# Second recurrence of a two-block layer: the inverse of one group of tokens in the same turn as the state steps of the group before

## The diff under test

The loop has seventeen turns instead of sixteen groups. In turn i TensorE does the inverse of group i and the state steps of group i-1, in ten slots A to J. Each slot holds a phase of both, and behind it come two filler quarters; the first and the last turn have one a slot, and so has slot J of every third turn. ScalarE and VectorE have the same slots. The two key buffers are doubled, the finished inverse goes to a tile of its own, `XF`, the turned matrix goes to the upper half of banks 4 and 5, and the update of the state to the upper half of banks 0 and 1. The values of a group are loaded after the outputs of the group before. The diff is cut: the removed loops and most of the renaming are left out, so nearly all lines shown are new.

```diff
+    AaKs, BTs = (q4("AaK0", 52), q4("AaK1", 186)), (q4("BT0", 54), q4("BT1", 162))
+    XF = place8("XF", 80 + cc["chunk"][0] / 256)
+    rtmp = place("rtmp", 94, [P, T])
...
+    SLOTS = "ABCDEFGHIJ"
+
+    def turns(i, slot):
+
+        if slot not in SLOTS[:7] and i == NG:
+            return 0
+        return 1 if i in (0, NG) or (slot == "J" and i % 3 == 0) else 2
+
...
+    for i in range(NG + 1):
+        b, s_ = i, i - 1
+        it_, tau = divmod(b, 4)
+        inv, st, nx = b < NG, s_ >= 0, b + 1 < NG
+        late, last_, first_ = st and s_ % 4 >= 2, s_ % 4 == 3, st and s_ % 4 < 3
+        back, back2, bonus = inv and tau == 0 and it_ > 0, inv and tau == 1 and it_ > 0, inv and tau == 3
+        mm_order += [("n", b), ("pairs", b)] * inv + [("ap", s_, 0)] * st
+        mm_order += [("u", s_, 0)] * st + [("s1", b)] * inv
+        mm_order += [("ds", s_, 0)] * st + [("s2", b)] * inv
+        mm_order += [("ap", s_, 1)] * st + [("s3", b)] * inv + [("wa", b + 1)] * nx
+        mm_order += [("u", s_, 1)] * st + [("ya", b, 0)] * inv
+        mm_order += [("ds", s_, 1)] * first_ + [("ys", s_)] * late + [("yb", b, 0)] * inv
+        mm_order += [("y", s_)] * late + [("ya", b, 1)] * inv + [("bonus", it_)] * bonus
+        mm_order += [("yb", b, 1), ("tok", b)] * inv
+        mm_order += [("ya", b, 2)] * inv + [("ar", b)] * (inv and tau >= 2) + [("mean", it_ - 1)] * back
+        mm_order += [("yb", b, 2), ("av", b)] * inv + [("var", it_ - 1)] * back
...
+        def F(n=1):
+            for _ in range(n):
+                next(fill, None)
 
         def wa(g):
...
         def crossed(o, lo, left, right):
             for m in range(4):
...
                                                 right(q, 4 * h + m), start=True, stop=True)
             return last
 
+        def level_a(b, l):
+            pe.wait_ge(S("rw_dve"), vv("xl", b, l - 1) if l else vv("x3", b))
+            crossed(4, 0, iN, lambda q, m: iX[rows(q), m, :])
+            crossed(4, T, iX, lambda q, m: CT(7)[rows(q), :]).then_inc(S("rw_mm"), 1)
+            mm.here("ya", b, l)
+
+        def level_b(b, l):
+            pe.wait_ge(S("rw_act"), aa("x", b, l))
+            pe.wait_ge(S("rw_dve"), vv("y", b, l))
+            crossed(4, 0, iB, lambda q, m: iA[rows(q), m, :]).then_inc(S("rw_mm"), 1)
+            mm.here("yb", b, l)
+
+        def with_state(g, c):
+            pe.wait_ge(S("rw_mm"), mm("av", g))
+            pe.wait_ge(S("rw_dve"), vv("state", g, 0) if c else vv("state", g - 1, 1) if g % 4 else vv("s0", g // 4))
+            for m in range(4):
+                for h in range(2):
+                    last = nc.tensor.matmul(banks[2 + h][rows(c ^ h), m * CHUNK:(m + 1) * CHUNK], TmA[g % 2][rows(h), m, rows(c)],
+                                            stv(g, c)[rows(h), m, :], start=False, stop=True, skip_group_check=True)
+            last.then_inc(S("rw_mm"), 1)
+            mm.here("ap", g, c)
+
+        def solved(g, c):
+            pe.wait_ge(S("rw_act"), aa("rh", g, c))
+            pe.wait_ge(S("rw_dve"), vv("xl", g, 2))
+            for m in range(4):
+                for h in range(2):
+                    q, k = rows(c ^ h), 4 * h + m
+                    last = nc.tensor.matmul(banks[2 + h][q, T + m * CHUNK:T + (m + 1) * CHUNK], XF[q, k, :], RH[q, k, :],
+                                            start=True, stop=True)
+            last.then_inc(S("rw_mm"), 1)
+            mm.here("u", g, c)
+
+        def state_step(g, c):
+            o = lambda h, m: banks[c][rows(h), T + m * CHUNK:T + (m + 1) * CHUNK]
+            pe.wait_ge(S("rw_act"), aa("tok", g))
+            for m in range(4):
+                for h in range(2):
+                    q = rows(c ^ h)
+                    nc.tensor.matmul(o(h, m), TK[q, h, 1, m, :], Vtok[q, h, m, :], start=m == 0, stop=False, skip_group_check=True)
+            pe.wait_ge(S("rw_act"), aa("u", g, c))
+            for m in range(4):
+                for h in range(2):
+                    q = rows(c ^ h)
+                    last = nc.tensor.matmul(o(h, m), TK[q, h, 0, m, :], U_[q, 4 * h + m, :], start=False, stop=True,
+                                            skip_group_check=True)
+            last.then_inc(S("rw_mm"), 1)
+            mm.here("ds", g, c)
+
+        out_y = lambda h, c, m: banks[2 + c][rows(h), m * CHUNK:(m + 1) * CHUNK]
+
         pe.wait_ge(S("lora_ready"), 1)
         pe.wait_ge(S("kk_root"), WT)
         wa(0)
         pe.wait_ge(S("whole_ready"), 5)
...
+        F(4)
         v_turn(pe, WT - 1)
...
+        for i in range(NG + 1):
+            b, s_ = i, i - 1
+            it_, tau = divmod(b, 4)
+            inv, st, nx = b < NG, s_ >= 0, b + 1 < NG
+            late = st and s_ % 4 >= 2
+            back = inv and tau == 0 and it_ > 0
+            AT_, BT_, AaK = (t_[b % 2] for t_ in (TmA, BTs, AaKs))
+
+            if inv:
+                pe.wait_ge(S("rw_dve"), vv("tilde", b))
+                if b:
+                    pe.wait_ge(S("rw_dve"), vv("xl", b - 1, 2))
                 for m in range(4):
...
                     for h in range(2):
                         for c in range(2):
...
+                            last = nc.tensor.matmul(banks[4 + h][rows(c ^ h), m * CHUNK:(m + 1) * CHUNK], AT_[rows(h), m, rows(c)],
+                                                    BT_[rows(h), m, rows(c)], start=True, stop=True)
+                last.then_inc(S("rw_mm"), 1)
+                mm.here("n", b)
+                if s_ > 0 and (s_ - 1) % 4 < 3:
+                    pe.wait_ge(S("rw_dve"), vv("state", s_ - 1, 1))
+                if it_ and tau == 0:
+                    pe.wait_ge(S("rw_dve"), vv("bonus", it_ - 1))
+                if it_ and tau == 1:
+                    pe.wait_ge(S("rw_dve"), vv("varx", it_ - 1))
+                for k, left in enumerate((BT_, AaK)):
+                    for m in range(4):
+                        o = k * T + m * CHUNK
+                        for h in range(2):
+                            for c in range(2):
+                                last = nc.tensor.matmul(banks[h][rows(c ^ h), o:o + CHUNK], left[rows(h), m, rows(c)],
+                                                        AT_[rows(h), m, rows(c)], start=True, stop=True)
+                last.then_inc(S("rw_mm"), 1)
+                mm.here("pairs", b)
+            if st:
+                with_state(s_, 0)
+            F(turns(i, "A"))
+
+            if st:
+                solved(s_, 0)
+            if inv:
+                pe.wait_ge(S("rw_dve"), vv("a", b))
+                crossed(4, 0, iT, lambda q, m: iA[rows(q), m, :])
+                crossed(4, T, iA, lambda q, m: iT[rows(q), m, :]).then_inc(S("rw_mm"), 1)
+                mm.here("s1", b)
+            F(turns(i, "B"))
+
+            if inv:
+                pe.wait_ge(S("rw_dve"), vv("aak", b))
...
+            if st:
+                state_step(s_, 0)
+            if inv:
+                pe.wait_ge(S("rw_act"), aa("b2", b))
+                pe.wait_ge(S("rw_dve"), vv("x0", b))
+                crossed(4, 0, iB, lambda q, m: iX[rows(q), m, :] if m < 4 else iS[rows(q), m - 4, :])
+                crossed(4, T, iC, lambda q, m: iB[rows(q), m, :]).then_inc(S("rw_mm"), 1)
+                mm.here("s2", b)
+            F(turns(i, "C"))
+
+            if st:
+                with_state(s_, 1)
+            if inv:
+                pe.wait_ge(S("rw_dve"), vv("a4", b))
+                for m in range(8):
+                    for c in range(2):
+                        last = nc.tensor.matmul(b8(4)[rows(c), m, :], iT[rows(c), m, :], iX[rows(c), m, :], start=True, stop=True)
+                last.then_inc(S("rw_mm"), 1)
+                mm.here("s3", b)
+            if nx:
+                wa(b + 1)
+            F(turns(i, "D"))
+
+            if st:
+                solved(s_, 1)
+            if inv:
+                level_a(b, 0)
+            F(turns(i, "E"))
+
+            if st and s_ % 4 < 3:
+                if nx:
+                    pe.wait_ge(S("rw_act"), aa("sig", b + 1))
+                state_step(s_, 1)
+            if late:
+                pe.wait_ge(S("rw_act"), aa("u", s_, 1))
+                for k in range(2):
+                    for m in range(4):
+                        for h in range(2):
+                            last = nc.tensor.matmul(out_y(h, k, m), stv(s_, k)[rows(h), m, :], LcE[s_ % 2][rows(h), m, rows(k)],
+                                                    start=m == 0, stop=False, skip_group_check=True)
+                last.then_inc(S("rw_mm"), 1)
+                mm.here("ys", s_)
+            if inv:
+                level_b(b, 0)
+            F(turns(i, "F"))
+
+            if late:
+                pe.wait_ge(S("rw_dve"), vv("ar", s_))
+                pe.wait_ge(S("rw_mm"), mm("ys", s_))
+                for k, right in ((1, None), (0, U_)):
+                    for m in range(4):
+                        for h in range(2):
+                            for c in range(2):
```

(299 more changed lines are left out.)

287 lines of the change are left out of this document (65 added, 222 removed).

## The computation

```python
def wkv_scan(r, v, decay, k, a_in, b_in, s0, reverse):
    def step(S, inp):
        rt, vt, wt, kt, at, bt = inp
        sa = jnp.einsum('bhij,bhj->bhi', S, at)
        S = S * wt[:, :, None, :] + sa[..., None] * bt[:, :, None, :] + vt[..., None] * kt[:, :, None, :]
        return S, jnp.einsum('bhij,bhj->bhi', S, rt)
...
        y_c, s_ctx_end = wkv_scan(r_c, v_c, *dirs_c[d], s0, reverse=(d == 1))
        y_l, _ = wkv_scan(r_l, v_l, *dirs_l[d], s_ctx_end, reverse=(d == 1))
...
    g_na, g_pool, g_rw = jnp.split(jax.nn.sigmoid(keep(merge_logits)), N_BRANCH, axis=-1)
    merged = g_na * (b_na @ w_branch[0]) + g_pool * (b_pool @ w_branch[1]) + g_rw * (b_rw @ w_branch[2])
    out = merged @ w_out
```

## Baseline

| | |
|---|---|
| Time, median of 3 runs | 3522.66 us (3508.55 to 3524.37) |
| Span of the profiled execution | 3509.6 us; no other time of that execution is listed |
| TensorE matmul busy | 3348.3 us, 95% of the span |
| TensorE weight load busy | 3018.6 us, 86% |
| VectorE busy | 2167.6 us, 62% |
| ScalarE busy | 1570.8 us, 45% |
| TensorE share of the chain that ended last | 81% |

### One profiled run, no edit

The page is one execution under the profiler, slowest core; times in us unless marked ns, Lnnn a source line. Parts: engine busy times, 40 slices in busy tenths (PEclk is TensorE's granted clock), DMA queues, the critical chain, the costliest instruction groups (busy, mean ns, idle before and its releaser), DMA issues.

```text
span 3509.6 us, 82431 instructions
## 1 busy us (share of the span) xinstructions
PE 3348.3 (95%) x37052; PEld 3018.6 (86%) x37052; DVE 2167.6 (62%) x3328; ACT 1570.8 (45%) x2415; POOL 179.4 (5%) x254
## 2 busy tenths in 40 slices
PE   7999999899889999999999999999999999999988
PEld 7888988889868888888888888988889898888987
DVE  8555745556557888885646544355565665666565
ACT  5433433444434444444434444333554555545433
POOL 0000000000000000000001010001211011011010
PEclk9999999999989999999999999999999999999999
DMA  5544644665435555555553343434433333333364
GB/s 202 202 164 174 215 166 166 265 249 175 162 115 176 192 188 188 190 191 204 190 182 128 115 146 120 156 123 162 151 126 126 110 126 122 116 122 123 107 224 155
DMA packets 94400, 571.58 MB, mean 163 GB/s; under 512 B 12689, under 2 KB 20913, under 8 KB 32097
## 3 DMA queue, kind: packets, MB, share of 16 engines
q1 hardware_dynamic: 80496, 511.85, 41.5%
q0 software_dynamic: 13552, 54.46, 4.7%
HBM read 535.98 MB, written 30.28 MB: 161 GB/s over the span
## 4 chain that ended last, share of the span: by engine, by line
PE 81%; DVE 9%; ACT 5%; issue 2%; DMA 2%; POOL 0%; SPq 0%; DVEq 0%; ACTq 0%; POOLq 0%
PE banks L292 16%; PE banks L293 8%; PE banks L2170 4%; PE banks L1042 4%; PE banks L316 3%; PE banks L317 3%; PE banks L318 3%; PE banks L1043 3%; PE banks L1044 3%; PE banks L2379 3%; PE banks L2171 3%; PE banks L2172 3%; PE banks L279 3%; PE banks L280 3%; PE banks L281 3%
## 5 line engine op out<-in xcount | busy, mean ns | idle before, releaser
L259 DVE TENSOR_TENSOR w_lo<-ring,w_hi 128x2048 fp32r<-128x2048 f32 x274 | 629.4, 2297 | 422.6 <-ACT w_hi L253 422.5
L253 ACT CAST w_hi<-ring 128x2048 fp32r<-128x2048 f32 x274 | 522.7, 1908 | 230.1 <-PE banks L293 99.4
L292 PE MATMUL banks<-x_two,w_hi 128*128 128x512 f32 x1408 | 490.7, 393 | 0.0
L293 PE MATMUL banks<-x_two,w_lo 128*128 128x256 f32 x1408 | 395.2, 281 | 0.0
L1042 PE MATMUL banks<-x_two,w_hi 128*128 128x256 f32 x1152 | 347.4, 302 | 15.4 <-DVE w_lo L1109 15.2
L2226 DVE TENSOR_TENSOR w_lo<-ring,w_hi 128x512 fp32r<-128x512 f32 x316 | 216.1, 687 | 198.5 <-ACT w_hi L2183 198.0
L1043 PE MATMUL banks<-x_two,w_hi 128*128 128x256 f32 x1152 | 330.0, 286 | 0.0
L1044 PE MATMUL banks<-x_two,w_lo 128*128 128x256 f32 x1152 | 329.7, 286 | 0.0
L2170 PE MATMUL banks<-XK,w_hi 128*128 128x256 f32 x1024 | 316.2, 309 | 11.9 <-DVE w_lo L2226 11.9
L292 PEld LDWEIGHTS banks<-x_two,w_hi 128*128 128x128 f32 x1408 | 264.5, 188 | 58.2
L2171 PE MATMUL banks<-XK,w_hi 128*128 128x256 f32 x1024 | 289.4, 283 | 0.0
(11 more groups left out here) (570 smaller groups left out, 7757.3 us busy)
## 6 DMA issues: line engine op xcount, KB each, us to landing
ring<-in_w_up SPq DMA_DIRECT2D x88, 1024.0 KB, 4.8
ring<-in_w_dil SPq DMA_DIRECT2D x72, 1024.0 KB, 5.0
mod_ring<-in_w_mod SPq DMA_DIRECT2D x48, 1024.0 KB, 8.1
ring<-in_w_logit SPq DMA_DIRECT2D x48, 1024.0 KB, 5.0
ring<-in_w_down SPq DMA_DIRECT2D x44, 1024.0 KB, 4.8
ring<-in_w_delta SPq DMA_DIRECT2D x32, 1024.0 KB, 4.9
ring<-in_w_out SPq DMA_DIRECT2D x32, 1024.0 KB, 4.9
ring<-in_w_na SPq DMA_DIRECT2D x32, 1024.0 KB, 4.8
```

The costliest lines, as they stand in the source:

```text
L253: nc.scalar.copy(w_hi[:, s, 0:w], ring[:, s, 0:w]).then_inc(S("panel_hi"), 4)
L259: nc.vector.tensor_tensor(w_lo[:, s, 0:w], ring[:, s, 0:w], w_hi[:, s, 0:w].bitcast(F32), ALU.subtract).then_inc(S("panel_split"), 1)
L292: nc.tensor.matmul(out_ap, hi, both, start=first_, stop=False)
L293: return nc.tensor.matmul(out_ap[:, 0, :], lo, both[:, 0, :], start=False, stop=last_)
```

## On the chip

New time over old: 1.009, so slower.

The kernel takes 3548.5 us, median of 5 runs (3544.15 to 3560.85), against 3522.66 us before: a ratio of 1.009, 95% interval 1.0064 to 1.0116. By this ratio it is slower by near 0.9% (by the two medians alone, 0.7%), where 1.1% faster was forecast.

The account below looks back on a forecast made before the run. The prediction took TensorE to bound the recurrence, busy for 775.78 of 800 us. Its terms, -34 - 12 + 6 = -40 us from 3522.66, gave near 3484 us, range 3462 to 3508.

Parts of the forecast that it names:

- Fewer visits, 34 us: In the recurrence, TensorE visits small matmuls 167 times instead of 308; 141 fewer at 0.24 us each give 34 us.
- Half of the idle time gone, 12 us: In the recurrence, two quarters, near 2.9 us, cover each dependency, so half of TensorE's 24 us idle time goes: 12 us.
- The way to lose that it named: Last three slots of a turn: stacked VectorE work makes TensorE wait some 3 us or more per turn; 3530 us, slower 0.06.
- Nothing left to cover the close, 6 us: Last turn: one quarter a slot and no filler behind it for the closing mean and variance; 6 us put back.

## Afterwards

### Why the prediction was wrong

**The main cause.** TensorE's wait for filler panels rose from near 14 us to 69 us. Of these, 45 us lie in six of the sixteen turns, in which each panel began between the two quarters of a slot, and most of the rest in slots H to J of the others. A panel can start on TensorE when all its four quarters are split into halves, by ScalarE and then VectorE. These engines take their quarters of a slot behind the slot's group work, and that work starts only when TensorE has done the slot's small matmuls. If a panel begins at the head of the next slot, ScalarE and VectorE have two quarters and the next small matmuls for it, by estimate some 4 us (24 matmuls 0.12 us apart, and about 1 us); if it begins inside the slot, they have one quarter, near 1.45 us. In slot H of turn 4 ScalarE then still had 4.9 us ahead of the cast, a table load and five activations among it, and TensorE stood 4.7 us. With TensorE made to wait for no panel (its fillers multiplied a tile that stays in place) the kernel took 3501.99 us in place of 3548.5. Moving five spared quarters, so that nearly all panels begin at the head of a slot, took it from 3548.5 to 3511.75 us, and the panel waits from 69.0 to 31.3 us; moving them so that panels begin inside a slot in turns 2 to 15 took it to 3604.75 us, with 111.3 us of panel waits. Putting ScalarE's exponentials behind the casts in that one slot, and leaving the spared quarters where they were, took it to 3515.22 us, with 43.2 us.

**The order on ScalarE.** In the trace the cast waits behind the exponentials, and where it is put ahead of them it runs right behind the copy of TK. The Trainium skill states the rule behind this order in "PSUM — Partial Sum Buffer", section "Engine vs sequencer instructions": the queues of ScalarE and VectorE are strictly first in, first out. The traces agree. The table load among the exponentials takes 1.28 us in the trace. For it the Trainium skill, "ScalarE: Activation LUTs", section "What ACT_TABLE_LOAD costs", has about 1283 ns, and a drain of about 1380 ns beside it. The trace agrees with the first and shows no room for the second: the copy ahead of the load ends 0.02 us before it, and the next activation starts 0.01 us behind it.

**Fewer visits, 34 us: right in mechanism, a little small.** A visit is a stay of TensorE at small matmuls between two fillers. The prediction put 0.24 us, without any wait, at each and counted 141 fewer. From the first filler matmul to the last (closing panels that use the same lines included) the trace before has 312 visits and the trace after 169. What they cost is read best from the kernel before and the kernel after when the fillers of both multiply a tile that stays in place, so that TensorE waits for no panel: with the idle time taken out, this stretch lasts 888.7 us with 312 visits and 848.5 us with 169. So 143 visits fewer gave 40 us, 0.28 us each. In the kernel after, the stretch is 38 us longer than in the kernel before all the same. Its idle time rose from 38.5 to 96.6 us, by 58. Without idle time it is only 20 us shorter (868.3 against 888.3 us), not 40: it spends 65 us at half the clock, where it spends 27 when it waits for no panel, and by estimate half of these 38 us is what is missing. The sum, -40 + 58 + 20, is the 38 us. (The prediction's own terms, -34 - 12 + 6, give 3483 us and not 3484, which changes nothing.)

**Half of the idle time gone, 12 us: the step that failed.** The prediction started from 24 us of idle time in a window of 800 us, said that two quarters, near 2.9 us, now cover each dependency, and took off half. The idle time in that window became 79 us. The small phases stand ahead of both quarters; the fillers' own dependency, a panel's halves, does not have this cover, because its deadline can lie between the two. The prediction had named this wait as the largest of the old ones, 11.8 us, and then treated it like the others; in the same window it became 66.2 us. Nor did the small phases gain: their waits in the window are 12 us where they were 10, and 49 us once TensorE waits for no panel. That the single quarters of every third turn shift the panels against the slots can be counted in the diff: 8 + 10 + 20 + 20 + 19 = 77 quarters stand ahead of turn 4, which four does not divide, and no even number of quarters makes up for it.

**The way to lose that it named** was near in place and right only in part in mechanism. It put waits of 3 us a turn at the panels and at the next group's first product, from VectorE's work and the filler halves in the last three slots, for 3530 us, and gave a loss a chance of 0.06. The waits at these two came to over 4 us a turn, nearly all at panels; the first product waited 7.3 us in all, 6.3 of it once, in the first turn. That wait was there behind the other: with TensorE made to wait for no panel, the first product waited 18.5 us in 800. But where a panel begins in a slot, which decided the loss, was not named, and the largest waits stood behind ScalarE's work in slot H, not VectorE's.

**Nothing left to cover the close, 6 us: right in kind, but not in the sum.** The prediction put 6 us back because no filler is left behind the last mean and variance. TensorE waits 5.5 us for the last low half of the result (b_lo), where it waited 1.1, and 1.9 us for the squares; but the wait of 8.4 us for a full panel's split, which the kernel before had there, is gone. From the closing panels' first matmul to the end the kernel after is 5 us shorter.

**The clock.** The mean granted clock in 2500 to 3300 us fell from 1.00 to 0.97. It falls behind waits: in the kernel after it is still 1.00 over the 4.7 us of idle time shown, and half just behind (columns as for the windows above; the clock is the third number from the end):

```profile
2738.50:2743.20 4.70, 0.02 (x1) 0.00 (x0) 0.69 (x1) 4.67 (x8) 0.00 (x0) 1.00 0.00 0
2743.60:2745.50 1.90, 1.90 (x11) 1.90 (x10) 0.69 (x1) 1.03 (x3) 0.00 (x0) 0.50 0.71 142
```

At half the full clock, 1.2 GHz, fillers start 0.21 us apart instead of 0.12: a quarter takes 1.1 us more. So by estimate a wait of 4.7 us cost near 6.

**What the pipeline is worth.** With TensorE made to wait for no panel in either kernel, the one with the change (the pipelined one) takes 3501.99 us and the other 3510.64 us. It gains 8.7 us and not the 40 us of its fewer visits, because other waits take the place of those at panels: idle time in the stretch of the fillers is 64 us against 33. The largest, in 800 us of it, are the next group's first product behind the last join of the inverse (18.5 us) and the last level of the inverse behind ScalarE's copy (16.7 us). With the panels used and beginning at the head of slots, 3511.75 us is 0.2% under the kernel before, with an interval of 0.02 to 0.4%.

**What stays open.** Even there 31 us of panel waits are left, nearly all in slots H, I and J. The trace shows ScalarE's exponentials and VectorE's preparation of the next group in these slots; both moves together, the panels at the head of slots and the exponentials behind the casts, were not run. For the waits inside slots other than H the moved quarters show that the place of the panel's beginning decides; which operation of ScalarE or VectorE is the late one there was not taken apart.

### What to carry to other kernels

When one stream of work fills the gaps of another, write down for both streams the last point at which each result must be there, and look where the filler's own boundaries fall among the slots: work that the consumer starts in the middle of a slot has only the rest of that slot, whatever stands behind it. On every helping engine put first in a slot what is needed soonest, here the cast of 0.6 us ahead of 3.9 us of exponentials. When a wait is the largest in the profile, ask what the change does to that very wait before assuming that more cover helps all of them.

### What the runs showed of the hardware

Each stay of TensorE at 64x64 matmuls between 128x128 filler matmuls cost 0.28 us with idle time taken out: 143 fewer of them made the same stretch 40 us shorter, 848.5 against 888.7 us, where TensorE waits for no panel. The granted clock went to half behind single waits of 2.2 to 6.3 us in a stretch that was busy otherwise, and the trace of the kernel after has 58 us at half clock between 2475 and 3345 us, where the one before has 3.4.
